# A new interleaving order for the delta-rule stage, with projection pieces twice as long

**Profiler page.** The page is one execution under the profiler, slowest core; times in us unless marked ns, Lnnn a source line. Parts: engine busy times, 40 slices in busy tenths (PEclk is TensorE's granted clock), DMA queues, the critical chain, the costliest instruction groups (busy, mean ns, idle before and its releaser), DMA issues.

```text
span 2317.6 us, 29442 instructions
## 1 busy us (share of the span) xinstructions
PE 2257.4 (97%) x11742; PEld 1847.0 (80%) x11742; DVE 1301.9 (56%) x2038; ACT 982.1 (42%) x1719; POOL 354.3 (15%) x343
## 2 busy tenths in 40 slices
PE   8999999989999999999999999999999999999999
PEld 6777878768778876888899999876767888888887
DVE  5654665377665437767777677345556534532432
ACT  3354444443222236544545553365555323421421
POOL 1002041131001111222333233111110001000000
PEclk9999999999999999999999999999999999999999
DMA  5211332245555122211111111210101342333332
GB/s 202 85 61 64 102 108 83 73 154 185 193 173 184 59 82 96 63 60 33 46 33 36 48 24 28 87 56 18 38 29 66 133 135 82 100 92 99 100 92 82
DMA packets 64855, 201.92 MB, mean 87 GB/s; under 512 B 7216, under 2 KB 14144, under 8 KB 64336
## 3 DMA queue, kind: packets, MB, share of 16 engines
q1 hardware_dynamic: 64656, 199.99, 26.7%
q10 hardware_dynamic: 64, 0.05, 0.0%
HBM read 193.41 MB, written 6.60 MB: 86 GB/s over the span
## 4 chain that ended last, share of the span: by engine, by line
PE 84%; DVE 9%; ACT 4%; issue 1%; DMA 1%; POOL 0%; SPq 0%; ACTq 0%; DVEq 0%
PE ps L136 80%; PE ps L139 4%; DVE sb L175 3%; DVE sb L167 3%; DVE r L167 2%; ACT sb L148 2%; ACT r L148 1%; DVE r L175 1%; ACT L146 1%; DMA sb<-decays 1%; DVE sb L172 0%; DMA sb<-in_w_aq 0%; POOL sb L167 0%; DVE sb L161 0%; POOL sb L158 0%
## 5 line engine op out<-in xcount | busy, mean ns | idle before, releaser
L136 PE MATMUL ps<-r 128*128 128x512 f32 (+2 forms) x7176 | 1601.4, 380 | 33.6 <-DVE r L167 19.2
L136 PEld LDWEIGHTS ps<-r 128*128 128x128 f32 (+1 forms) x7176 | 1278.6, 189 | 295.4 <-DVE r L167 28.3
L167 DVE TENSOR_TENSOR r<-sb,r 128x1024 fp32r<-128x1024 f32 (+3 forms) x397 | 421.3, 1071 | 428.0 <-ACT r L148 428.0
L148 ACT ACTIVATE r<-sb 128x1024 fp32r<-128x1024 f32 (+3 forms) x445 | 382.2, 878 | 641.7 <-PE ps L136 499.5
L136 PE MATMUL ps<-sb 128*128 128x128 f32 (+4 forms) x3436 | 620.7, 325 | 20.6 <-ACT sb L148 13.0
L136 PEld LDWEIGHTS ps<-sb 128*128 128x128 f32 x3436 | 454.8, 190 | 130.8 <-issue 69.5
L167 POOL TENSOR_TENSOR sb<-sb 128x512 f32<-128x512 f32 (+3 forms) x227 | 276.0, 1220 | 1486.4 <-ACT sb L148 888.6
L148 ACT ACTIVATE sb<-ps 128x256 f32<-128x256 f32 (+3 forms) x491 | 208.2, 446 | 336.0 <-PE ps L136 189.6
L175 DVE SCALAR_TENSOR_TENSOR sb<-sb 128x512 f32<-128x512 f32 (+5 forms) x232 | 228.5, 997 | 35.2 <-ACT sb L148 33.9
L167 DVE TENSOR_TENSOR sb<-ps,sb 128x512 f32<-128x512 f32 (+2 forms) x238 | 141.7, 605 | 130.8 <-PE ps L136 118.5
L148 ACT ACTIVATE sb<-sb 128x512 f32<-128x512 f32 (+6 forms) x339 | 175.8, 535 | 90.6 <-POOL sb L167 29.6
(11 more groups left out here) (30 smaller groups left out, 323.5 us busy)
## 6 DMA issues: line engine op xcount, KB each, us to landing
sb<-in_w_mlp SPq DMA_DIRECT2D x60, 512.0 KB, 3.5
sb<-in_w_mod SPq DMA_DIRECT2D x48, 512.0 KB, 4.5
sb<-in_w_qkv SPq DMA_DIRECT2D x24, 512.0 KB, 3.7
sb<-in_w_g SPq DMA_DIRECT2D x20, 512.0 KB, 4.4
sb<-in_w_u SPq DMA_DIRECT2D x20, 512.0 KB, 4.3
sb<-in_w_out SPq DMA_DIRECT2D x16, 512.0 KB, 3.5
sb<-in_w_down SPq DMA_DIRECT2D x16, 512.0 KB, 3.7
sb<-in_w_gate SPq DMA_DIRECT2D x16, 512.0 KB, 3.7
```

The costliest lines, as they stand in the source:

```text
L136: return QUIET if self.e is None else self.e.matmul(o, l, r, start=start, stop=stop)
L148: return self.e.activation(o, i, f, bias=bias, scale=scale)
L167: return QUIET if self.e is None else self.e.tensor_tensor(o, a, b, op)
```

**Starting point.**

| | us |
|---|---|
| median of 3 runs (lowest to highest) | 2320.59 (2319.24 to 2323.82) |
| the profiled execution, its own time | 2319.24 |
| its span | 2317.6 |
| TensorE matmuls busy | 2257.4 (97%) |
| TensorE weight loads busy | 1847.0 (80%) |
| VectorE busy | 1301.9 (56%) |
| ScalarE busy | 982.1 (42%) |
| GpSimd busy | 354.3 (15%) |

**Reference program.**

```python
qkv = jax.nn.silu(_centred_conv(qkv, conv_w))          # qkv = h @ w_in columns
q, k, v = jnp.split(qkv, ...);  q = _l2norm(q);  k = _l2norm(k)
...
# _chunk_gated_delta, per head and direction
decay = jnp.where(tri, jnp.exp(jnp.where(tri, diff, 0.0)), 0.0)
a_mat = jnp.where(strict, jnp.einsum('bhnid,bhnjd->bhnij', kb, k) * decay, 0.0)
t_mat = lax.linalg.triangular_solve(eye + a_mat, eye, ...)      # an inverse for each block of tokens
u = jnp.einsum('bhnij,bhnjd->bhnid', t_mat, vb)
...
def step(s, inp):                                       # one block of tokens after the other
    v_new = u_i - jnp.einsum('bhcd,bhde->bhce', w_i, s)
    o_i = jnp.einsum('bhcd,bhde->bhce', qd_i, s) + jnp.einsum('bhcj,bhje->bhce', qk_i, v_new)
    s = s * gl_i[..., None, None] + jnp.einsum('bhcd,bhce->bhde', kd_i, v_new)
    return s, o_i
```

**Patch.** The order tables of all five engines in the delta-rule stage are replaced. Projections on TensorE yield after every four slices instead of two (12 matmuls to a turn), so that the table holds 80 effective `s` turns in place of 176; the number of turns of the other kinds of work is the same, apart from one turn of some generators at the end that does nothing. Five places waited for the end of both recurrence directions of an earlier head, together or each in turn; they now wait for that of the backward direction alone. No arithmetic, tile or transfer is added or removed. The tables of VectorE, ScalarE and GpSimd are left out below.

```diff
@@ -902,36 +902,35 @@
         }
 
         TURNS = {
-            "PE": ("pppppppsssssssgsggpppppppppssssssssssppssssbbppppppppsssbssbsbssbpppppppppsbspppppppppbssbBBsbsbssbB"
-                "sbppbBsBbbbbBssssssBpbpppppppssbBssbBsbBbBpbBbBppppppppsbBsbBBsbcdsbcdsdcbcdsdcscbbdcsdcpppppppppdcs"
-                "cdcsdcdcsdcdsdcBBdscscdssdBssppBsBsBsbbBppppppppssbBsbBssbBsbBpbBbBppppppppsbBbBBpppppppppbcdsbdcscb"
-                "cdBBcscdsdssbdcppcdscscsdcdbbdcdsdcBcsdcdBcpdcBdpppppppdsssbbBspsbBppppppppsbBsbBpppppppppbssbBsbBsb"
-                "BbBsBbBBppbcscbcdBBdcpcsdbdcBdbbcBdcdBdcpppppppscdcdBdcBsdcBcdsdcBsdcBscdBsdbbpppppppppsssbBsbBsbBbB"
-                "BpppppppppbcdsbcdsbcdBBsbcssbcdBsbcdppbdcsbdcdcbbdcBcdBdcBcdcdBdcBcdpcdBdbbBspppppppssbBssbsbsBsbpBp"
-                "pppppppsbBbBBpppppppppbcdsbcdBBbcdsbcdsbcdsbcdscBsscdbbcsdcppdcsdscBdpcssdcBpppppppsdcdcscdBssdBdbbp"
-                "ssbsBbppppppppBssbBbBpppppppppbBsbBsBbBBBBsbcssbcdBppbcsdsbdBcbcdBdcbbdcBcdBdcBdcpdcdcBdcpppppppcdBd"
-                "cBdcscdBdbBbsBsbBBBBsbcdsbsbBcdsBbcBdbBbBcdbdcBdcbBcdcBdBcdbdBdcBcdBcdpcdcdbcdBBpcdcdcbdcscdbbdcsdcs"
-                "cdscdcdcsdcsdcdcsdcsdcdcsdcsdcd"),
...
-            "SP": ("wwwbBwwkwkwwwkbwwkwkBwbwwwBwbwwwBbwwBwbwwBwbwwwBbwBwkwkwkwkwww"),
+            "PE": ("pssspgppgpppgpspsssppppppsppsbpBppsbppsBbsbBpspBbpBspBbBpbBpbpppBspBbppBppppBsBpbpBsBbdcpsdpcbcpscdp"
+                "pBdcbsdpcbpBsbBdsdbbscsBbsdcpdBbpcpdscdbcpBdcppbdcpscdpscdbdpcdcpppbppppBbBppppBbsBbBsbpBppspBpbBpsB"
+                "bsBBbcdsbBdcscBdsBbpcsbpbcdsdBbdsdcdcBdcppdbdcsppdpcbpcdbppdcscdBcbcscdBpcpdbpBbBsbBbppppBpppBpspBbB"
+                "bBcdbcdppscdBppbbpdcdpdcdcpcdBBccscdcdbdcbBcdcbdpcdpcbpcdBpppbBpdbdBbppBbppBbpBsBpppppbBpbBppsBbpppB"
+                "bpsBbcdscdbpdbpcsBcdpcdscdBbbpdscscpdcBBdbpcdBcdbpcdcdsppcpdcbcdcBdpbBdsBbBbpBppbBbBppppppbBbBppbBps"
+                "BbdpcsdcbpdcpspppBdcpscdpcdcddcdpbbcbdsdBbccscdbpdBpBbpcBpcdcBcdpBdscpppdbBpbBpppbBpppsbBbppppBpbsBb"
+                "sppBbpBspppBbcdpbpcddcbBsdcbcbdsscdbcdcBBdccdcBbdcBpbcdsdcbdcdbdcBcdBppdBbBbpppppsBpbBbpBbpBpppppspp"
+                "bBpsbBpspBbpcdpsdpcspcdBspcdpcdscdpbBcbpsbddBBcdcBbdcdBdcbdpcpdccbdpcddcpbcBppbppBbBbpBbBbBbBbBbBBbc"
+                "dcsdcdcdcdcdcdcdpcdcdcbdcdcdcdcdcdcBBddbc"),
...
+            "SP": ("wwbwBwwkwwkwBkwbwwkwwwBwbwwwBwbwwBbwwwBbwwwBbwkwwwBbBkwkkkwbwk"),
         }
 
         def walk_streams(table, engine, streams):
@@ -1938,7 +1937,7 @@
                 if what == "w_gate":
                     b = ring[0] % 3
                     ring[0] += 1
-                    yield from project(e, CI[what, i], KT, [(b, NT, *HX, hx)], 2)
+                    yield from project(e, CI[what, i], KT, [(b, NT, *HX, hx)], 4)
                     free[b], BK["early", i] = [("early", i)], b
                     yield
                     continue
@@ -1951,7 +1950,7 @@
                     bs.append(ring[0] % 3)
                     ring[0] += 1
                 pcs = [(bs[0], NT, *HX, hx)] + ([(bs[1], NC, *HC, hc)] if which else [])
-                yield from project(e, CI["w_qkv", which * 8 + h], KT, pcs, 2)
+                yield from project(e, CI["w_qkv", which * 8 + h], KT, pcs, 4)
                 for b, _ in zip(bs, range(2)):
                     free[b] = [("raw", r, _)]
                 BK["raw", r] = bs
@@ -2019,7 +2018,7 @@
                 if what == "silu":
                     e.wait_ge(*at("cv", r, 4))
                     if h >= 3 and which < 2:
-                        fence(e, [("b_q", h - 3), ("b_qd", h - 3, 1)] if which == 0 else [("c_k", h - 3, d, 5) for d in range(2)])
+                        fence(e, [("b_q", h - 3), ("b_qd", h - 3, 1)] if which == 0 else [("c_k", h - 3, 1, 5)])
                     if which == 2:
                         e.wait_ge(*at("unit", r - 1))
                     for n0, n, i in pieces_of(which):
@@ -2048,7 +2047,7 @@
                     dst = kn if which == 1 else vn
                     e.wait_ge(*at("row", r, g))
                     if h >= 3 and g == 0:
-                        fence(e, [("c_kd", h - 3, d, 4) if which == 1 else ("c_r", h - 3, d, 5) for d in range(2)])
+                        e.wait_ge(*(at("c_kd", h - 3, 1, 4) if which == 1 else at("c_r", h - 3, 1, 5)))
                     e.act(S(dst + b0 * 128, nb * 128), P(BK["row", r, g] * 512, nb * 128), ACT.Copy).then_inc(*up("rows", r, g))
                 yield
 
@@ -2158,9 +2157,9 @@
                 yield
             if i == 0:
                 e.wait_ge(*at("unit", 3 * h))
+                if h >= 2:
+                    e.wait_ge(*at("c_o", h - 2, 1, 5))
                 for d in range(2):
-                    if h >= 2:
-                        e.wait_ge(*at("c_o", h - 2, d, 5))
                     e.tt(S(QDD[h % 2][d], NT), S(q, NT), S(EX[d], NT), MU).then_inc(*up("b_qd", h, d))
                     yield
             e.wait_ge(*at("b_k", h, i))
@@ -2224,7 +2223,7 @@
                         v = e.act(S(V_ + f_, (128, nb), (2 * s, 64 // s), s), P(o + f_, (128, nb), (2 * s, 64 // s), s), ACT.Copy)
                     else:
                         if h >= 2:
-                            e.wait_ge(*at("c_x", h - 2, d, 5))
+                            e.wait_ge(*at("c_x", h - 2, 1, 5))
                         v = e.act(S(U_[d], W_), P(o, W_), ACT.Copy)
                     v.then_inc(*up("b_uc", h, i, d, lv))
                     yield
```

More of the change, by code:

```diff
@@ L915, in program @@
[L915 to L931, removed]
@@ L932, in program @@
-            "POOL": ("bBBbcbbbdBBBbbbbbBBcddcbcdbcdcdBBBbbbBBdccdBBBcdccddbbbbbBBcdcBBBdcdbccdbdbbbBBcdBBcBdcdcbdcdbbbbBBc"
-                "dBBBcdcbdccdbdbbbBBBBBcdcdcbdbccddbbbBBBBBcddccdddccdcdccdcd"),
-            "SP": ("wwwbBwwkwkwwwkbwwkwkBwbwwwBwbwwwBbwwBwbwwBwbwwwBbwBwkwkwkwkwww"),
+            "PE": ("pssspgppgpppgpspsssppppppsppsbpBppsbppsBbsbBpspBbpBspBbBpbBpbpppBspBbppBppppBsBpbpBsBbdcpsdpcbcpscdp"
[7 more added lines that the diff above has]
+                "dcsdcdcdcdcdcdcdpcdcdcbdcdcdcdcdcdcBBddbc"),
@@ new lines, in program @@
+            "DVE": ("ggsgpppppgpgsgsspppppppspssgpbpBsbpsBsbpbsbBbBbssppbppbBBpBppsbppBpppBbBpbpBppbBpssBbBsBppBpbBpsBBBb"
+                "BppdpcsppbscdsbcpdpscpppbBBpsdbbbppssbbbbBbBppbdcdsbBcsdbcdppcBbppspppdcdcbsdppcbBbBBbpBppBpsbppppbp"
+                "sBpsBbsBsppBbppBpBBbppsbBBdsbcBbBpcdsbbpbBbsbbcsddBsbcpdBdcsbdscppdpbcbcddpcppBcpbBdpcsbpBbBbBbBBppp"
+                "pBpbspBBBbBpBpbcddcpbdbbdcscppbBcppsBdcbbdppcbBcdbbBcsdbcdpbcBdbpBpbdBbpppBbBBppppppbBbBsBpbpBbppbBp"
+                "sBBsBpppppsbdscBbbcbdsbbcdpbdcBpbBbppbBcpdcBdbBpcdpcdpbpcdpcpbdcpsBppbspBsdBbBsbBpbsBbBbpBbppBsBbspp"
+                "BppbppdcpBbbBcbdsbcpdsbBcdbpppdpppdcbbcbdBBpcBbpcdbpBbBcpdcBdBpppppcspdbBppbsBbBbBsbpssBpbspppppppBb"
+                "BbBspBBBbbdBcpdbcbpppppbbbcbdbsbcdbcBBcdpBdcBbBcspdppbdcbcdbdBcpBsdBbpBbpppBpbpBpspbspBBbsBbpppspbpB"
+                "sBpbbbcdBpdbpsBcbscpBdbspcBBbBpdpsbbdBcpsdcBbdBpdcbcpdpcdbcdpbcBbBbBbBbBbsBbBbBbBBbcdcdcdcdBbpbpcdcB"
+                "dcdpcdcdcdcpdcd"),
@@ new lines, in program @@
+            "ACT": ("gsppgpppsgppsgggsppspsssppbppppbbspbspBBssspppspsppppBbBbpsBBpbppbpppppsBBsBBppbpBbBdcssbpBspppbcppB"
+                "cpddsbsbpcpdbssbbdbcsdcppdsdcpcscpdppppsdsbbdpcppppcppBpbbBBBpspbpcBpspBbpppBBpbsbpBdsBsdcbbBsbdssBb"
+                "cbpccbpsddsddccpdppppppdccbbdpcdBBscsscdpppbpdbBpppBbbBBpppcBppBpbBbppBspbcdbdpBdccbdspdcbbccdBcbcdd"
+                "cpddcpcpdppppspbbpBBpbbspBBspppBpdppbBpbspBBpbpbssBBbbpccpBppdpbpcdsscdbbdpbpBsccdcdppccddcpsppdppcs"
+                "dpcbbdBBBbBbpdppspBsppbBbcppBpBsbbpBBpdbpcpbbppdcssppcbbddpcpdbdccdBdBccspdpppcpccsBBpdpppdbsbpBBcpp"
+                "bsppppppbdsBBsbbpppBpBbbppppssBBpsbbdcppdbcbbdcdcbBBccddccddpscbbdcdcsdBBpbbpppcppBpBpbbBBpsbbspppBp"
+                "pppBspppbsBpBbpscppbddpbbsspcddcBdpBspbcscdpdcdcdcdpdscpdcpbbpppcpBBpbbcBBbpbBBbbBBbbBBdccpddcddccdd"
+                "cscdcdcdcdcBcdddcb"),
@@ L935, in program @@
+            "POOL": ("bbBBbBbcbBBBddcBBcBbbbddbcbBcddBcBcBbBbdbcbBdbddcccBddcbcBdcdbBcBdBbbbcdBbdcBbcBdbBBbdccddcbbdccBbdd"
+                "cBbbBdcbBBcBddcbbdBcbbcBBbddcBcdbdbBcBcdBBbdbcBdcbcdbcdcddcdcdBc"),
+            "SP": ("wwbwBwwkwwkwBkwbwwkwwwBwbwwwBwbwwBbwwwBbwwwBbwkwwwBbBkwkkkwbwk"),
         }
```

**Effect.** The kernel now needs 0.88% more time.

The changed kernel takes 2342.49 us (median of 4 runs, 2339.05 to 2342.89) against 2320.80 us before (4 runs beside it, 2319.24 to 2323.82): ratio 1.0088, 95% interval 1.0074 to 1.0102, 21.7 us slower. The forecast was 2326 us with a range up to 2338 us: the direction was right, the size a quarter of what came.

What follows compares the result with a forecast made beforehand. The prediction took TensorE to bound the delta-rule stage, with about 8.4 us of listed idle time to win. It summed 2320.6 + 8 (tail) - 3 (inside) to about 2326 us, range 2311 to 2338.

Steps and rivals of the forecast that it cites:

- What bounds the stage: Delta-rule stage: TensorE's matmuls, busy 98.93 of 100 us, stay the same; the order can only change idle time, about 8.4 us.
- The last head without projection pieces: End of the stage: last head's recurrence loses some 4 us, its inverse levels about as much; the tail adds 8 us.
- What the pieces do inside the stage: Inner heads: ten projection pieces moved inside and the new mix there should recover perhaps 3 of the 8.4 us.
- Pieces of twelve matmuls: TensorE's projection turns in the delta-rule stage: pieces of twelve matmuls fill fewer gaps; no separate size given.
- The dropped waits: Delta-rule stage: the dropped waits stand on engines with idle time and count for nothing.

**Why the size was wrong.**

**What bounds the stage.** The prediction said that TensorE's matmuls bound the stage and that the change could only move its idle time. That held: the matmuls are the same 3,940 records, and the stage grew by 21.7 us while the gaps (the time from one start to the next beyond the usual distance, from 0.05 us on) grew by 17.9 us, from 33.1 to 51.0 us. The clock has a small part: it stayed full through the stage before, and fell in two stretches after, one behind a wait of 1.87 us and one at a wait of 1.44 us (0.83 on average over 10 us, that is one part of it at the 1.2 GHz level). At 0.17 of 10 us lost in each, that is some 3.4 us, an estimate, most of which already counts among the gaps. With the new order's projection pieces cut back to six matmuls the clock stayed full through the stage and the kernel was 22.6 us slower all the same.

**The last head without projection pieces.** The prediction said that the last head's inverse levels and its recurrence would run against each other with nothing in between and lose some 4 us each, 8 us in all. From the recurrence of the seventh head on, the gaps grew from 4.5 to 13.4 us, by 8.9 us. The timeline of the last recurrence in the changed kernel (start, us, what, idle before) shows the form it takes:

```profile
1476.31 1.62 PE L136 MATMUL ps<-sb 128*128 128x128 f32 x8 [0.24 <-ACT sb L148]
1478.11 0.75 PE L136 MATMUL ps<-sb 128*128 128x128 f32 x4 [0.19 <-DVE sb L175]
1479.06 0.75 PE L136 MATMUL ps<-sb 128*128 128x128 f32 x4 [0.20 <-ACT sb L148]
1479.99 0.75 PE L136 MATMUL ps<-sb 128*128 128x128 f32 x4 [0.18 <-DVE sb L175]
```

The list shows waits of only 0.18 to 0.24 us between the links, but two products, four records of 0.112 us, take 0.93 to 0.95 us from start to start (1478.11, 1479.06, 1479.99): half of that time TensorE stands. With the recurrence's operands replaced by a constant, the gaps of this part fell from 13.4 to 7.4 us, and from 4.5 to 3.1 us in the order before, so its links make 4.6 of the 8.9 us. The size was right, its parts only by half: the last recurrence's gaps rose by 5.0 us (0.7 to 5.7), near the 4 us forecast, but those of the last head's levels by 0.7 us (2.6 to 3.3). The last recurrence does not run beside these levels: it starts at 1475.2 us, when they end. The seventh head's recurrence runs there, and its gaps rose by 3.3 us (0.7 to 4.0), which the prediction did not name; that the sum came out is partly luck.

**What the pieces do inside the stage.** The prediction let the pieces that were moved inside, and the new mix there, recover 3 us. This is the step that failed. Up to 1130 us the new order did recover 8.8 us; from there to the seventh head's recurrence it lost 14.4 us, and 3.4 us more at the start, where a wait for a weight split took 1.87 us. Taken together the interior lost 9.0 us where a gain of 3 us was forecast. The prediction looked at the waits that the new order could take away, 8.4 us as listed, and had no term for waits that it would make there.

In the middle of the stage the recurrence turns' gaps rose from 4.4 to 19.1 us; the third head's recurrence alone has 9.2 us (1.5 before). One such place in it in the changed kernel, TensorE first, then VectorE and GpSimd:

```profile
1149.72 0.74 PE L136 MATMUL ps<-sb 128*128 128x128 f32 x4 [0.22 <-DVE sb L175]
1151.38 0.94 PE L136 MATMUL ps<-sb 128*128 128x128 f32 x6 [0.91 <-DVE sb L175]
1153.76 2.93 PE L136 MATMUL ps<-sb 128*128 128x128 f32 x12 [1.44 <-POOL sb L172]
```

```profile
1149.84 1.22 DVE L167 TENSOR_TENSOR r<-sb,r 128x1024 fp32r<-128x1024 f32 x1
1150.98 0.34 DVE L175 SCALAR_TENSOR_TENSOR sb<-ps,sb 128x128 f32<-128x128 f32 x1
1151.24 0.95 DVE L175 SCALAR_TENSOR_TENSOR sb<-sb 128x768 f32<-128x768 f32 x1
1152.32 0.91 DVE L167 TENSOR_TENSOR sb<-sb 128x512 f32<-128x512 f32 x1
```

```profile
1149.90 1.63 POOL L172 TENSOR_SCALAR sb<-sb 128x128 f32<-128x128 f32 x1
1151.50 1.18 POOL L167 TENSOR_TENSOR sb<-sb 128x256 f32<-128x256 f32 x1
1152.66 1.04 POOL L172 TENSOR_SCALAR sb<-sb 128x128 f32<-128x128 f32 x1
```

What TensorE computes at 1149.72 has to be evicted before its next product, by an operation of 0.34 us that stands in VectorE's queue behind a weight split of 1.22 us; TensorE goes on at 1151.38. The product after that needs decayed keys that GpSimd makes behind a mask of 1.18 us, in an operation that itself takes 1.04 us. VectorE is 69% busy over the stage, ScalarE and GpSimd less, but in these stretches short steps of the recurrence stand behind long operations of the next heads' preparation, and TensorE has no other turn to take since its order is fixed. With the recurrence's operands replaced by a constant the wait for these keys stayed, and was 2.14 us long:

```profile
1152.49 1.60 PE L136 MATMUL ps<-sb 128*128 128x128 f32 x12 [2.14 <-POOL sb L172]
```

Across this middle part (from 1130 us to the seventh head's recurrence, cut into stretches of 10 us) TensorE is busy less than 92% in 8 of 28 stretches after the change and in 1 of 27 before. GpSimd is busy 69% on average in those 8 and 16% in the other 20; before, it is over 61% in none.

**Pieces of twelve matmuls.** The prediction gave a small part of the loss to the length of the pieces. In the new order they cost nothing that shows: with the pieces cut back to six matmuls the kernel took 2344.98 us, 22.6 us over the kernel before. In the old order the length is worth a great deal: four slices per turn with nothing else changed took 2386.79 us, 64.4 us over it, and 29.9 us over it with the long pieces moved to better places.

**The dropped waits.** The prediction counted the waits for both directions' ends, which now ask for the backward one alone, for nothing. They were not tried alone, but the trace before bears it out: for each of the six heads that such a wait can concern, the forward direction's last products came first, by 0.7 to 6.0 us, so asking for both came to the same as asking for the backward one, and the old waits held nothing up that the new ones do not.

**The main cause, and what stays open.** The loss is TensorE's waiting in an order that fits the moments of readiness less well: 60 waits of 0.2 us and more in the stage where there were 25 (32.1 us against 12.6), and the growth stands in the turns of the recurrence (8.2 to 29.2 us of gaps), two fifths of it at the end, where no projection pieces are left. The two largest new entries among the listed waits of its products are VectorE's L175, which evicts the recurrence's steps (7.7 us, none before), and GpSimd's L172, which makes its decayed keys (3.6 us, none before). With the recurrence's products reading a constant tile in place of the results of the step before, 9.9 of the 21.7 us came back, and the order before won 6.2 us by the same step; so these links alone make 3.7 us of the difference between the orders, and 18.0 us stand with the links gone. There the gaps before the recurrence's products are still 15.4 us, against 1.7 us in the order before, most of them before the product that reads the decayed keys (6.2 us) and the one that then waits for nothing but a free bank of PSUM, where TensorE writes its products (5.5 us). Four stretches of lowered clock, where the order before has none, have a part in the 18.0 us (some 6.8 us at 0.17 of 10 us each, an estimate that overlaps with the gaps).

What property of the old order keeps those waits away is not settled. Its short pieces belong to it, as the 64.4 and 29.9 us with long ones show, but do not suffice: with short pieces in the new order 22.6 us remained. Nor is it only how far the next head's preparation is ahead: a newly made order that kept the old lead with long pieces took 2345.41 us, within 3 us of two that kept the new lead (2347.88 us and 2347.45 us with long and short pieces). That GpSimd's work falls together with the recurrence is seen in the changed kernel and was not tried by itself; it cannot be all, since the order with the old lead was 25.4 us slower with only one stretch of 10 us over 70% in its middle part, where the changed kernel has five. No run changed the order of VectorE, ScalarE or GpSimd alone, and none made the old lead anew with short pieces.

**What to carry to other kernels.**

Where one engine is 98% busy and its order is fixed in a table, a new table has more to lose than to win: its idle time, 8.4 us as listed and 33.1 us with the short gaps here, limits what it can win, and no such sum limits what it can lose. A finer filler is worth what the order around it makes of it, so length and order have to be judged together, as 0, +64, +22 and +23 us for old and new order with short and long pieces show (old/short, old/long, new/long, new/short). Three orders made from the durations of a trace came out 25 to 28 us slower than the one before, so such an order is a start for trials on the chip and no substitute for them.

**What the runs showed of the hardware.**

GpSimd's multiplication of a 128x128 tile by a column took 0.86 us on average in the stage after the change and 0.70 us before, with the same 80 operations:

```profile
L172 POOL TENSOR_SCALAR sb<-sb 128x128 f32<-128x128 f32 x80 | 68.3, 860 | 71.8 <-PE ps L136 61.7 <-ACT sb L148 10.0
```

Where no VectorE operation with two inputs from SBUF ran meanwhile it took 0.61 us on average before and 0.63 after; such an operation met 20 of the 80 before (0.94 us on average) and 41 after (1.08 us). In the place shown above it took 1.63 and 1.04 us, and ended both times 0.47 us after VectorE's operation that was running when it began (the weight split, which ended at 1151.06, and the one at 1152.32, which ended at 1153.23).

The Trainium skill (SBUF — State Buffer, section "SBUF: two separate sides") says that a VectorE operation with two SBUF inputs and a GpSimd operation that reads SBUF take a shared port pair exclusively, and that the later one waits for the whole instruction. By that rule, the trace agrees: the same operation costs more where it meets more of VectorE's two-input work. So a new order changes the durations that it is planned with.
